# Rotary partners of q and k by on-chip transfers in place of a permutation product, in a two-block sequence model

## The edit

The permutation product is taken out. ScalarE starts four transfers for each half of k and q, which copy lines 8 to 15 of `mx` to lines 0 to 7 of `mrot`, and 0 to 7 to 8 to 15, and the same from line 64 on. The sign of the first eight lines moves to the sine table. The transfers are started ahead of the step's scores. The multiplications ("roped") come after the step's second `fill` and `mix` in the first attention, and after its first `fill` and `dturn`, where they were, in the second. The rope no longer takes a turn in `ring`. `mrot` and `mvr` lay at the same address before as well. The other lines of `mrot` are multiplied with a sine table of zeros.

```diff
-        self.mvr, self.mrot = at("mvr", [512], F32, r0 + 16384), at("mrot", [512], F32, r0 + 16384)
+        self.mvr = at("mvr", [512], F32, r0 + 16384)
+        self.mrot = self.mvr
...
# the plan, steps of the first attention
         s = n % 12
         if s == 0:
             out.append(("begin", t + 1, 0))
+        e = extra(t, s)
+        if e and e[0] == "rot":
+            out.append((*e, 0))
         banked("z", it)
...
-        e = extra(t, s)
-        if e:
+        if e and e[0] != "rot":
             banked(*e)
         out.append(("fill", 1, 0))
...
         if e and e[0] == "rot":
+            out.append(("roped", e[1], 0))
             out.append(("split", e[1], 0))
...
# the plan, steps of the second attention
         if at(m, 2):
             out.append(("coef", at(m, 2), 0))
+        out.extend((*e, 0) for e in diff_extra(t, s) if e[0] == "rot")
         if at(m, 0):
             banked("dz", at(m, 0))
...
         for e in diff_extra(t, s):
-            banked(*e)
             if e[0] == "rot":
+                out.append(("roped", e[1], 0))
                 out.append(("split", e[1], 0))
+            else:
+                banked(*e)
         out.append(("fill", second, 0))
...
# TensorE
-    def rot(t, which, c, r):
-        pe.bank(2 * r)
-        pe.wait_ge("dve_prj", ("in", t, which, c))
-        pe.x.matmul(K.bank(2 * r), K.m("rot"), K.mx[:, :]).then_inc(*S.up("pe_prj", ("rot", t, which, c)))
-        pe.banks[2 * r] = [("dve_prj", ("sin", t, which, c))]
...
# ScalarE
+    def rot(t, which, c):
+
+
+        if (which, c) != ("k", 0):
+            act.wait_ge("dve_prj", ("rope", t, *(("k", 0), ("k", 1), ("q", 0))[2 * (which == "q") + c - 1]))
+        elif t > 4:
+            act.wait_ge("dve_prj", ("rope", t - 1, "q", 1))
+        act.wait_ge("pe_prj", ("flip", t - 1, 1))
+        act.wait_ge("dve_prj", ("in", t, which, c))
+        for b in (0, 64):
+            for o in (0, 8):
+                act.x.dma_start(K.mrot[b + o:b + o + 8, :],
+                                K.mx[b + 8 - o:b + 16 - o, :]).then_inc(*S.up("ld_rot", (t, which, c) if b + o == 72 else (t, which, c, b + o), 16))
...
# VectorE
-    def rot(t, which, c, r):
+    def roped(t, which, c):
         c0, c1 = HALVES[c]
         X, tmp = K.mx[:, :], K.mrot[:, :]
         dve.wait_ge("ld_rope", 0)
-        if which == "k" and c == 0:
-            dve.wait_ge("pe_prj", ("flip", t - 1, 1))
-        dve.wait_ge("pe_prj", ("rot", t, which, c))
-        dve.x.tensor_tensor(tmp, K.bank(2 * r), K.mcs[:, 1, c0:c1], ALU.mult).then_inc(*S.up("dve_prj", ("sin", t, which, c)))
+        dve.wait_ge("ld_rot", (t, which, c))
+        dve.x.tensor_tensor(tmp, tmp, K.mcs[:, 1, c0:c1], ALU.mult).then_inc(*S.up("dve_prj", ("sin", t, which, c)))
         dve.wait_ge("dve_prj", ("sin", t, which, c))
         dve.wait_ge("pool_prj", ("cos", t, which, c))
         dve.x.tensor_tensor(X, X, tmp, ALU.add).then_inc(*S.up("dve_prj", ("rope", t, which, c)))
...
# GpSimd
     def rot(t, which, c):
         c0, c1 = HALVES[c]
         pool.wait_ge("ld_rope", 0)
-        pool.wait_ge("pe_prj", ("rot", t, which, c))
+        pool.wait_ge("ld_rot", (t, which, c))
...
# the sine table
     for b in (0, 8, 64, 72):
-        c[b:b + 8], s[b:b + 8] = np.cos(ang), np.sin(ang)
+        c[b:b + 8], s[b:b + 8] = np.cos(ang), np.sin(ang) * (1.0 if b % 64 else -1.0)
```

More of the change, by code:

```diff
@@ L2549, in pe_mixer @@
             flip(*arg, r)
-        elif what == "rot":
-            rot(*arg, r)
         elif what == "dz":
@@ L2710, in act_mixer @@
             flip(*arg, r)
+        elif what == "rot":
+            rot(*arg)
         elif what == "split":
@@ L2966, in dve_mixer @@
             total(*arg)
-        elif what == "rot":
-            rot(*arg, r)
+        elif what == "roped":
+            roped(*arg)
         elif what == "coef":
```

## The program it belongs to

```python
def partial_rope(t, pos):
    half = ROPE_DIM // 2          # 8
    inv_freq = ROPE_THETA ** (-jnp.arange(0, ROPE_DIM, 2, dtype=jnp.float32) / ROPE_DIM)
    ang = pos.astype(jnp.float32)[:, None] * inv_freq[None, :]
    cos, sin = jnp.cos(ang), jnp.sin(ang)
    tf = t.astype(jnp.float32)
    x1, x2, rest = tf[..., :half], tf[..., half:ROPE_DIM], tf[..., ROPE_DIM:]
    out = jnp.concatenate([x1 * cos - x2 * sin, x2 * cos + x1 * sin, rest], axis=-1)
    return out.astype(t.dtype)

    # in token_mixer
    q1, q2 = hd(dq[..., 0, :]), hd(dq[..., 1, :])     # hd applies partial_rope
    k1, k2 = hd(dk[..., 0, :]), hd(dk[..., 1, :])
    a1 = causal_block_attention(q1, k1, v)
    a2 = causal_block_attention(q2, k2, v)
    diff_o = a1 - lam.astype(a1.dtype) * a2
```

## The kernel as it stood

| | before |
|---|---|
| median of 3 runs | 3604.82 us (3602.58 to 3608.97) |
| profiled execution, own time | 3603.15 us |
| profiled execution, span | 3601.3 us |
| TensorE busy | 3481.0 us, 97% of the span |
| VectorE, ScalarE, GpSimd busy | 62%, 44%, 44% |
| share of the chain that ended last | TensorE 80%, VectorE 12%, ScalarE 5% |
| 256 KB `hs_scratch<-u` transfers, median from issue to landing | 2.5 us |

### One profiled run, no edit

One profiled execution on the slowest core, in us unless ns is written; L12 is line 12 of the kernel. 1 busy time (PEld: TensorE's weight loads), 2 busy tenths in 40 slices (PEclk: granted clock), 3 DMA queues, 4 the chain that ended last, 5 costly groups with the idle time before them and its releaser, 6 DMA issues.

```text
span 3601.3 us, 49424 instructions
## 1 busy us (share of the span) xinstructions
PE 3481.0 (97%) x19522; PEld 2894.0 (80%) x19522; DVE 2237.6 (62%) x2980; ACT 1582.1 (44%) x2900; POOL 1568.5 (44%) x1062
## 2 busy tenths in 40 slices
PE   8999999899999899999999999999999999999988
PEld 6888888666666677888888799999977988888877
DVE  7667786633356739767786776654377705656554
ACT  5333344423345635333344544431176325555543
POOL 3555554243432333555554243332262124444465
PEclk9999999999999899999999999999999999999999
DMA  3224475200000121224485111131212120000014
GB/s 130 103 97 151 168 272 193 92 30 24 24 30 18 54 81 69 99 97 158 149 278 193 50 48 47 42 107 59 68 37 85 40 94 24 29 21 25 30 65 158
DMA packets 141415, 318.64 MB, mean 88 GB/s; under 512 B 16384, under 2 KB 18976, under 8 KB 140800
## 3 DMA queue, kind: packets, MB, share of 16 engines
q1 hardware_dynamic: 132368, 281.80, 23.3%
q0 software_dynamic: 6256, 31.07, 2.3%
q10 hardware_dynamic: 2560, 2.61, 0.2%
HBM read 248.05 MB, written 67.37 MB: 88 GB/s over the span
## 4 chain that ended last, share of the span: by engine, by line
PE 80%; DVE 12%; ACT 5%; issue 2%; POOL 1%; ACTq 0%; DVEq 0%; POOLq 0%
PE ps L1036 7%; PE ps L1038 7%; PE ps L1037 7%; PE ps L416 6%; PE ps L417 5%; PE ps L418 5%; PE ps L1054 4%; PE ps L1056 4%; PE ps L1055 4%; PE ps L4734 3%; PE ps L4736 3%; PE ps L4735 3%; PE ps L2311 2%; PE ps L2313 2%; PE ps L2312 2%; PE ps L4839 2%
## 5 line engine op out<-in xcount | busy, mean ns | idle before, releaser
L390 POOL TENSOR_TENSOR wlo<-raw,whi 128x1024 fp32r<-128x1024 f32 x154 | 376.9, 2451 | 485.0 <-ACT whi L381 484.9
L416 PE MATMUL ps<-xh,whi 128*128 128x352 f32 (+3 forms) x1360 | 456.4, 336 | 9.0 <-POOL wlo L390 2.9
L417 PE MATMUL ps<-xh,wlo 128*128 128x352 f32 (+3 forms) x1360 | 439.1, 323 | 0.0
L418 PE MATMUL ps<-xl,whi 128*128 128x352 f32 (+3 forms) x1360 | 438.5, 322 | 0.0
L937 POOL TENSOR_TENSOR fwl<-fpb,fwh 128x512 fp32r<-128x512 f32 x204 | 299.8, 1479 | 291.8 <-ACT fwh L927 291.5
L937 POOL TENSOR_TENSOR fwl<-fpa,fwh 128x512 fp32r<-128x512 f32 x202 | 294.3, 1467 | 285.1 <-ACT fwh L927 285.1
L416 PEld LDWEIGHTS ps<-xh,whi 128*128 128x128 f32 x1360 | 257.9, 190 | 26.0 <-issue 11.1
L417 PEld LDWEIGHTS ps<-xh,wlo 128*128 128x128 f32 x1360 | 257.4, 189 | 9.4 <-issue 2.4
L418 PEld LDWEIGHTS ps<-xl,whi 128*128 128x128 f32 x1360 | 257.4, 189 | 3.4
L1036 PE MATMUL ps<-fxh,fwh 128*128 128x512 f32 x640 | 249.1, 389 | 2.3 <-issue 2.3
L1037 PE MATMUL ps<-fxh,fwl 128*128 128x512 f32 x640 | 249.0, 389 | 0.0
(11 more groups left out here) (555 smaller groups left out, 9003.6 us busy)
## 6 DMA issues: line engine op xcount, KB each, us to landing
raw<-in_w_dram SPq DMA_DIRECT2D x154, 512.0 KB, 3.5
hs_scratch<-u SPq DMA_DIRECT2D x176, 256.0 KB, 2.5
u<-hs_scratch SPq DMA_DIRECT2D x118, 256.0 KB, 2.8
fpa<-in_fg_dram SPq DMA_DIRECT2D x88, 256.0 KB, 3.7
fpb<-in_fg_dram SPq DMA_DIRECT2D x88, 256.0 KB, 3.6
fpa<-in_fd_dram SPq DMA_DIRECT2D x88, 256.0 KB, 3.2
fpb<-in_fd_dram SPq DMA_DIRECT2D x88, 256.0 KB, 3.6
acc<-hs_scratch SPq DMA_DIRECT2D x80, 256.0 KB, 2.7
```

Source lines behind the costliest of these rows:

```text
L390: pool.x.tensor_tensor(K.wlo[n % 3][:, :], K.raw[n % 2][:, :], K.whi[n % 3][:, :], ALU.subtract).then_inc(*S.up("w_lo", n))
L416: pe.x.matmul(out, wh, xh, start=k == 0, stop=False)
L417: pe.x.matmul(out, wl, xh, start=False, stop=False)
L418: last = pe.x.matmul(out, wh, xl, start=False, stop=k == K - 1)
```

## A guess before measuring

TensorE was taken to set the pace from 955 to 1210 us. Gains of 13.8 and 1 us less charges of 3 and 1.5 us gave about 10 us off 3604.8: 3594.5 us, from 3587 to 3605.

## Timing with the edit

New time over old: 1.003, so close to no change.

The changed kernel takes 3615.09 us (median of 11 runs, 3612.71 to 3620.68) where the kernel before takes 3604.13 us beside it (11 runs). The ratio is 1.003, with a 95% interval of 1.0021 to 1.0038: slower by about 11 us. The profiled execution took 3614.99 us, with a span of 3613.2 us.

What follows compares the result with a forecast made beforehand.

Steps and rivals of the forecast that it cites:

- Removed: Attention beside projection, 955 to 1210 us: sixteen permutation products at 0.86 us of TensorE's time go, 13.8 us gained.
- the ring: Ring of two score buffers: the product no longer takes a turn, so scores alternate strictly; a microsecond or so gained.
- Issues: 64 small transfers on ScalarE's queue, 0.33 us each, about 1.3 us per group of four; charged 0.2 x 16, 3 us.
- the argument that idle time takes them: ScalarE is idle half of the stretch, and mostly that idle time takes the issues, 21 us in all.
- Latency: Issues and landing, 1.3 + 2.5 us, just fit before VectorE needs the partner; some late groups charged 1.5 us in all.
- The 4 us: Time from the projected half, written from 991.10 us, to VectorE taking up its partner at 995.74 us.
- The other side: Transfers land 2 us later, rope chains end after the next product: 16 x 2 us waits, 3623 us; slower by over 0.2%: 0.14.

## Looking back

### Why the prediction was wrong

It said 3594.5 us, from 3587 to 3605, with 0.66 for faster; 3615.1 us came, 11 us slower.

**The main cause.** The rotated half is ready later, and engines that take their work in order stand for it. With the transfers issued but awaited by nobody the kernel took 3599.0 us; with both VectorE and GpSimd waiting for them, as in the changed kernel, 3615.1 us: the waits cost 16 us. With VectorE's wait alone, or GpSimd's alone, it took 3609.8 and 3609.9 us. Against the kernel before, the sum of sine and cosine product started 6.5 us after the projected half and not 5.0 us (medians of eight halves), VectorE stood 48.0 us and not 28.3 us at the sine product and the sum, and TensorE stood 22.2 us for VectorE to empty the projection's bank, not 5.2 us (11.4 us when nobody waited for the transfers). Added up, 12.3 us gained by taking the product out, 6.1 us lost to the issues and 16.1 us to the waits make 9.9 us slower; 11 us were measured.

**Removed: nearly right.** Sixteen products at 0.86 us, 13.8 us, and 1 us for the ring were expected. With the transfers left out the kernel took 3592.9 us, 12.3 us less than before. No run tells the microsecond for the ring apart.

**Issues: too small.** The price of an issue, 0.33 us, was read off a weight load from DRAM. Between two on-chip buffers an issue held the queue for 0.63 us, 2.5 us for a group of four. The issues were charged 3 us and cost 6.1 us (3592.9 to 3599.0 us). At 0.32 us each, with eight lines copied to DRAM, they cost nothing (3592.7 us), so the argument that idle time takes them held at the price that it assumed.

**Latency: the step that failed.** The prediction put 1.3 + 2.5 us of issues and landing against 4 us between a projected half and its partner, and charged 1.5 us in all for what would not fit. It was 16 us. Four things were off:

- The 4 us were no slack. The row that they were read from has VectorE idle for 3.94 us of them, waiting for TensorE's product, and what stands behind in its order waited along.
- They were read in the first attention. In the second, where 12 of the 16 halves are rotated, the sine product of the kernel before started 2.6 to 3.8 us after the half in the first three halves of the second and third rotated head. With the transfers that was 4.3 to 4.9 us.
- The issues took 2.6 us of it, not 1.3.
- Where sine and cosine product now start together, in 11 of the 16 halves, the cosine product takes 1.79 us instead of 1.29 us, all of it ahead of the sum.

**The other side.** The prediction named a way to a slower kernel: transfers 2 us late, so that each rotation ends after the next product and 16 x 2 us of waits come, 3623 us in all. The lateness came: the sum started 1.5 us later by the medians, and 2.2 us later in one half of k looked at closely. The price didn't: the waits were 16 us and not 32 us, and the issues took 6 us that it left out. Nor is it shown that the next product is what waited, as a second buffer for the projected half changed the time by no more than the noise (3613.0 us).

**What fell on the way.** That the single buffer of the half holds up the next one: with a second buffer it took 3613.0 us, within the noise of 3615.1 us. That ScalarE's time for the issues is the whole loss: it is 6 us of it. With SyncE issuing them the kernel took 3631.9 us, as the transfers then started later still. With two buffers and the rotation one step later in the second attention it took 3608.9 us, 4 us less than with two buffers alone, which fits VectorE's standing in line as a part of the loss; moved in both attentions it took 3613.5 us.

**Open.** The later place cut VectorE's standing at the sine product and the sum from 49.1 to 16.2 us, yet gave back only 4 of the 16 us. TensorE's standing at the projection's bank fell from 22.3 to 15.2 us only, where it is 11.4 us when nobody waits for the transfers. So the way from the later half to the 16 us is shown in part; the rest was not tried. A part goes by the clock. From the run in which nobody waited to the changed kernel, TensorE's busy time for the same matmuls rose from 3470.7 to 3475.7 us and its standing from 125.5 to 137.5 us, so of the 16 us about 5 us are slower matmuls, beside granted clocks that fell, against the kernel before, from 1.00 to 0.92 between 1070 and 1130 us and from 0.97 to 0.93 between 1130 and 1180 us. That is read from one execution of each kernel; no run held the clock. Of why the later place costs the first attention 6 us there is only the trace.

### What to carry to other kernels

Before a small product on TensorE is replaced by a transfer, compare the moment at which its result is used, in every stage where it occurs, with issues plus landing, and follow each engine's order behind the user: 0.86 us of a busy engine was cheaper here than a rotated half that is ready 1.5 us later and for which engines stand in order. An engine's idle time before the use is no slack if other work stands behind it. Price an issue from one of the same kind (source and target), and count four small transfers as four issues. Leaving a step between the transfers and their first user, with a buffer for each, took off 6 us here (3608.9 us), and was still no faster than the product (3604.7 us on that chip).

### What the runs showed of the hardware

- An issue of eight lines of 2 KB took 0.632 us between two on-chip buffers (ScalarE's queue; 0.625 us on SyncE's) and 0.317 us from on-chip memory to DRAM. The Trainium skill, DMA: Bandwidth & Descriptors, section "Anatomy of one DMA — SWDGE (gpsimd) path", puts the sequencer's dispatch at about 50 ns for a transfer that GpSimd starts. ScalarE's and SyncE's queues were held for over ten times that at each on-chip issue, so for these queues the measurement decides.
- From the start of the last issue of a group to its landing, it was 1.97 us; the sine product that waited for it started 0.02 us later (a row of the chain of waits of the changed kernel):

```profile
1026.91 1.97 DMA mvr<-mx
```

- After TensorE had stood for VectorE, its matmuls ran slower for a while. In the changed kernel it stood 1.96 us up to 1034.58 us, at a granted clock of 1.00 from 1030 to 1035 us. From 1035 to 1040 us the mean was 0.66, so that it was at the lower level, 1.2 GHz and not 2.4 GHz, for a part of it. There a matmul of 128x512 took 0.63 us and not 0.40 us:

```profile
1034.89 0.40 PE L2319 MATMUL ps<-fxh,wlo 128*128 128x512 f32 x1
...
1036.27 0.63 PE L2320 MATMUL ps<-fxl,whi 128*128 128x512 f32 x1
```

- The cosine product on GpSimd took 1.29 us beside a sine product that reads PSUM, and 1.79 us when it started together with one that reads two on-chip operands. With GpSimd's wait alone, where the sine product was over by then, it took 1.29 us again. The Trainium skill, SBUF — State Buffer, section "Who interferes with whom", says that VectorE's `tensor_tensor` with both inputs in on-chip memory contends with GpSimd's reads. The trace agrees: 0.50 us longer, of the 0.69 us that the sine product lasts.
